# Half-size products in the gated linear unit, a split rotation, and two jobs opened at the start of an output stage

## The edit

1. The GLU's sixteen jobs (eight per block) run through `fast`, with a contraction of 1024: four matmuls per product and one weight block per job. Their activation quarters are summed once, at the start of the GLU.
2. The rotation: VectorE multiplies the bank by the cosine as soon as it is full, then ScalarE copies the swapped quarters and frees the bank. VectorE's multiplication by the sine and GpSimd's addition come in a step of their own, `rotate_end`, two yields later.
3. The output stages of the first two blocks run the first two products of the first two jobs before the rest of either. `s3`, the room for one of the weight sums, gets two places there.

```diff
--- before.py
+++ after.py
@@ -334,7 +334,7 @@
                 before_states = ExitStack()
                 lay[0]["outT"] = [regions[0][:, 4 * i + 4:4 * i + 8, :].rearrange("p k (h t) -> p (k h) t", h=2) for i in range(3)] + [
                     sb("outT0", [P, HT, 256], before_states)]
-                lay[0]["s3"] = Room([sb("s3_out0", [P, HT, P], before_states)])
+                lay[0]["s3"] = Room([sb(f"s3_out0{i}", [P, HT, P], before_states) for i in range(2)])
                 before_states.close()
             ssm_tiles(("Est", [PB, 2, 2, STEPS, GROUP]),
                       ("Bst", [PB, 2, 2, STEPS, GROUP]), ("Cst", [PB, 2, 2, 5, GROUP]), ("Em", [PB, 2, P]), ("Tm", [PB, P]))
@@ -357,7 +357,7 @@
             if l:
                 wide = ExitStack()
                 outT = sb("outT", [P, 4, HT, 256], wide)
-                m["outT"], m["s3"] = [outT[:, i, :, :] for i in range(4)], Room([sb("s3_out", [P, HT, P], wide)])
+                m["outT"], m["s3"] = [outT[:, i, :, :] for i in range(4)], Room([sb(f"s3_out{i}", [P, HT, P], wide) for i in range(2)])
                 wide.close()
             layer_mem.close()
             lay.append(m)
@@ -981,10 +981,13 @@
                     for name in ("rx", "ry"):
                         temps.take(name, l, h0, which, j)
 
-                def done(j):
+                def after(j, which=which):
+                    yield
+                    yield
+                    do("rotate_end", l, h0, which, j)
                     for name in ("rx", "ry"):
                         temps.give(name, l, h0, which, j)
-                yield from fast(split_job(l, (2 + which) * HALF + h0 * P, "rotate", h0, which, s3=lay[l]["s3_in"]), before=before, done=done)
+                yield from fast(split_job(l, (2 + which) * HALF + h0 * P, "rotate", h0, which, s3=lay[l]["s3_in"]), after, before=before)
 
         def value_products(l, h0):
             for h in (h0, h0 + 2):
@@ -1056,14 +1059,20 @@
         def glu(l):
             wg = d["w_glu"][l]
 
+            last = len(jobs) - 1
+            parts = Split(f"glu{l}", HT, lambda r, k, n: xTs[l][:, HT + HT // 2 * r + k:HT + HT // 2 * r + k + n, :], lambda k: [ssm_d.of("yT", l, k)],
+                          [pairs_of(hTs[l][:, 2 * i:2 * i + 2, :]) for i in range(4)], lambda: [full(last, 1)], {})
+            quarter(parts, 0, 4)
+            do("quarter_rest", parts, 0, 4)
+
             def y_dense(n0, use):
-                return Dense(wg, HT, n0, 256, False, lambda k: xTs[l][:, HT + k, :], lambda k: [ssm_d.of("yT", l, k)], use, (l, n0 % HALF // P))
+                return Dense(wg, HT, n0, 256, False, None, parts.ready, use, (l, n0 % HALF // P), parts, lay[l]["s3_in"])
             for n0 in range(0, HALF, 256):
                 for j in range(2):
                     temps.take("glu", l, n0 // P + j)
                     temps.take("z", l, n0 // P + j)
-                yield from dense(y_dense(HALF + n0, "glu_gate"))
-                yield from dense(y_dense(n0, "glu_out"))
+                yield from fast(y_dense(HALF + n0, "glu_gate"))
+                yield from fast(y_dense(n0, "glu_out"))
                 for j in range(2):
                     temps.give("z", l, n0 // P + j)
                     temps.give("glu", l, n0 // P + j)
@@ -1081,7 +1090,8 @@
                 do("o_store", j, k0)
 
         def add_gated(l, w, rhs, ready, parts=None, s3=None, late=()):
-            for n0 in range(0, D, 256):
+
+            def column(n0, late):
                 for j in range(2):
                     temps.take("old", l, n0 // P + j)
                     do("old_fetch", l, n0 // P + j)
@@ -1091,11 +1101,20 @@
                         sum_squares(l, n + j)
                     return leave(n + j - 3) if l == 2 and (n + j) % 4 == 3 else None
                 if parts:
-                    yield from fast(Dense(w, KT, n0, 256, False, rhs, ready, "residual", (l, n0 // P), parts, s3), after, () if n0 else late)
+                    yield from fast(Dense(w, KT, n0, 256, False, rhs, ready, "residual", (l, n0 // P), parts, s3), after, late)
                 else:
                     yield from dense(Dense(w, KT, n0, 256, False, rhs, ready, "residual", (l, n0 // P)), after)
                 for j in range(2):
                     temps.give("old", l, n0 // P + j)
+
+            columns = [column(n0, () if n0 else late) for n0 in range(0, D, 256)]
+            if l < 2:
+                for one in columns[0:2]:
+                    for n in range(2):
+                        next(one)
+                        yield
+            for one in columns:
+                yield from one
 
         def block_one(l):
             beside = beside_states(l)
@@ -2425,12 +2444,14 @@
 
             def rotate(jid, j, l, h0, which):
                 bank = banks.at(jid, j)
-                x, y = temps.at("rx", l, h0, which, j), temps.at("ry", l, h0, which, j)
                 dve.wait_ge(*att_d.of("rope"))
+                dve.wait_ge(*full(jid, j))
+                room(temps.clear("rx", l, h0, which, j))
+                dve.tensor_tensor(temps.at("rx", l, h0, which, j), bank[:, :], cosT[:, :], M).then_inc(*att_d.up("cosine", l, h0, which, j))
+
+            def rotate_end(l, h0, which, j):
+                y = temps.at("ry", l, h0, which, j)
                 dve.wait_ge(*att_a.of("swapped", l, h0, which, j))
-                room(temps.clear("rx", l, h0, which, j))
-                dve.tensor_tensor(x, bank[:, :], cosT[:, :], M).then_inc(*d_step.up())
-                banks.leave((jid, j), dve.mine())
                 dve.tensor_tensor(y, y, sinT[:, :], M).then_inc(*taken_d.up("qk", l, h0, which, j))
 
             def keep_v(jid, j, l, h0):
@@ -2818,7 +2839,7 @@
                          norm_roots=norm_roots, norm_scale=norm_scale, norm_final=norm_final, prm_turn=prm_turn, rope=rope, ada_sum=ada_sum, ada_total=ada_total, ada_out=ada_out, norm_square=norm_square,
                          keep_u=keep_u, c_turn=c_turn, ssm_params=ssm_params, c_power=c_power,
                          angle_turn=angle_turn, rotate_in=rotate_in, scan=scan, rotate_out=rotate_out, lags=lags,
-                         y_turn=y_turn, rotate=rotate, keep_v=keep_v, soften=soften, weigh=weigh, values=values,
+                         y_turn=y_turn, rotate=rotate, rotate_end=rotate_end, keep_v=keep_v, soften=soften, weigh=weigh, values=values,
                          head_out=head_out, glu_gate=glu_gate, glu_out=glu_out, residual=residual,
                          band=band_, band_rows=band_rows, gates=gates_, gate_sums=gate_sums, raw_clear=raw_clear, conv=conv, conv_rest=conv_rest, unit=unit, d_decay=d_decay,
                          d_beta=d_beta, d_kk=d_kk, d_kq=d_kq, d_kturn=d_kturn, d_vturn=d_vturn, d_open=d_open, d_first=d_first,
@@ -3136,11 +3157,12 @@
             def rotate(jid, j, l, h0, which):
                 bank, y = banks.at(jid, j), temps.at("ry", l, h0, which, j)
                 room(temps.clear("ry", l, h0, which, j))
-                act.wait_ge(*full(jid, j))
+                act.wait_ge(*att_d.of("cosine", l, h0, which, j))
                 for s in range(4):
                     a, z = 32 * s, 32 * (s ^ 1)
                     act.activation(y[z:z + 32, :], bank[a:a + 32, :], ACT.Copy).then_inc(
                         *(att_a.up("swapped", l, h0, which, j) if s == 3 else a_step.up()))
+                banks.leave((jid, j), act.mine())
 
             def two_constants():
                 room(passed("h2"))
@@ -3384,7 +3406,7 @@
                 pool.tensor_tensor(m["Tm"][:, :, :], ident.unsqueeze(1).broadcast_to([P, PB, P]), bc(m["prm"][:, 3, k * PB:(k + 1) * PB], P), M).then_inc(
                     *ssm_g.up("skip", l, k))
 
-            def rotate(jid, j, l, h0, which):
+            def rotate_end(l, h0, which, j):
                 dst, b = lay[l]["k" if which else "q"], (h0 // 2) % 2
                 room(passed("ssm", l))
                 if h0 >= 4:
@@ -3436,7 +3458,7 @@
                     pool.dma_start(band[:, h, :], bass.AP(band_dram.tensor, h * P * SW_W + 127, [[SW_W - 1, P], [1, 256]])).then_inc(
                         *band_in.landing())
 
-            steps = dict(vec_fetch=vec_fetch, ada_fetch=ada_fetch, powers=powers, angles=angles, bc_place=bc_place, lags=lags, rotate=rotate, band=band_,
+            steps = dict(vec_fetch=vec_fetch, ada_fetch=ada_fetch, powers=powers, angles=angles, bc_place=bc_place, lags=lags, rotate_end=rotate_end, band=band_,
                          d_qd=d_qd, oa_store=oa_store, oa_fetch=oa_fetch, v_fetch=v_fetch, band_fetch=band_fetch, fence=fence_of(pool))
             for kind, *a in plan:
                 if kind in steps:
```

## The computation

```python
for l in range(DEPTH):                       # DEPTH = 2
    mod = c_act @ w_ada[l] + b_ada[l]
    shift, scale, gate = jnp.split(mod, 3, axis=-1)
    h = rms_norm(x, norm_g[l]) * (1.0 + scale[:, None, :]) + shift[:, None, :]
    proj = h @ w_in[l]
    u, z_s, q, k, v, z_a = jnp.split(proj, splits, axis=-1)
    # s5_mixer: states, y = gelu(...), and then
    #   ab = y @ w_glu + b_glu                 (1024 -> 2048)
    #   out = ab[..., :1024] * sigmoid(ab[..., 1024:])
    y_s = s5_mixer(u, ...) * jax.nn.silu(z_s)
    q = apply_rope(q, cos, sin)   # [t1*cos - t2*sin, t2*cos + t1*sin]
    k = apply_rope(k, cos, sin)
    y_a = diff_attention(q, k, v, lam, sub_g[l], lambda_init) * jax.nn.silu(z_a)
    y = jnp.concatenate([y_s, y_a], axis=-1) @ w_out[l]
    x = x + gate[:, None, :] * y
```

## Where the time went without the edit

| what | value |
|---|---|
| median of 3 runs | 4110.71 us (4109.92 to 4111.05) |
| the profiled execution, its own time | 4109.78 us |
| span of its profile | 4107.6 us |
| mean granted TensorE clock | 0.987 |
| TensorE busy | 3971.8 us, 97% |
| VectorE busy | 2461.8 us, 60% |
| ScalarE busy | 899.9 us, 22% |
| GpSimd busy | 509.4 us, 12% |

### One profiled run, no edit

One profiled execution on the slowest core, in us unless ns is written; L12 is line 12 of the kernel. 1 busy time (PEld: TensorE's weight loads), 2 busy tenths in 40 slices (PEclk: granted clock), 3 DMA queues, 4 the chain that ended last, 5 costly groups with the idle time before them and its releaser, 6 DMA issues.

```text
span 4107.6 us, 46555 instructions
## 1 busy us (share of the span) xinstructions
PE 3971.8 (97%) x18296; PEld 3058.0 (74%) x18296; DVE 2461.8 (60%) x4446; ACT 899.9 (22%) x1643; POOL 509.4 (12%) x808
## 2 busy tenths in 40 slices
PE   6899999999999999999999999999999999999999
PEld 3565598755877556987558668888888888888888
DVE  5667657766763675677665446464645356766643
ACT  2222212232011322123421222121212123220000
POOL 0233211111121331111110000000000101100000
PEclk8999999999999999999999999999999999999999
DMA  9643334335652433443444342222222334434423
GB/s 331 208 134 118 118 129 129 121 122 161 187 168 66 132 120 104 148 138 113 140 159 131 125 112 62 67 72 67 72 67 65 114 95 137 134 104 139 133 98 108
DMA packets 382952, 508.01 MB, mean 124 GB/s; under 512 B 44828, under 2 KB 296079, under 8 KB 382223
## 3 DMA queue, kind: packets, MB, share of 16 engines
q1 hardware_dynamic: 300544, 344.36, 26.0%
q0 software_dynamic: 38480, 125.86, 9.9%
q10 hardware_dynamic: 43710, 34.83, 2.6%
HBM read 466.71 MB, written 38.27 MB: 123 GB/s over the span
## 4 chain that ended last, share of the span: by engine, by line
PE 81%; DVE 12%; ACT 4%; issue 2%; DMA 2%; ACTq 0%; DVEq 0%; SPq 0%
PE bank L108 79%; ACT tring L116 2%; PE bank L111 2%; DVE tring L129 2%; DVE tring L123 2%; DVE wring L123 1%; DMA side<-in_w_ada 1%; DVE bank L123 1%; DVE dring L123 1%; DVE sring L144 0%; DVE tring L126 0%; DVE region_b L123 0%; DVE dring L126 0%; DVE s_delta L123 0%; DVE s_in L123 0%
## 5 line engine op out<-in xcount | busy, mean ns | idle before, releaser
L108 PE MATMUL bank<-region_b,wring 128*128 128x256 f32 (+1 forms) x4416 | 1198.7, 425 | 6.8 <-ACT region_b L116 3.9
L108 PEld LDWEIGHTS bank<-region_b,wring 128*128 128x128 f32 x4416 | 828.8, 191 | 300.5 <-issue 205.6
L108 PE MATMUL bank<-region_a,wring 128*128 128x256 f32 (+1 forms) x3360 | 930.4, 430 | 7.1 <-DVE wring L123 7.1
L108 PEld LDWEIGHTS bank<-region_a,wring 128*128 128x128 f32 x3360 | 630.4, 191 | 242.3 <-issue 166.9
L123 DVE TENSOR_TENSOR tring<-bank,tring 128x256 f32<-128x256 f32 (+1 forms) x325 | 141.6, 436 | 436.5 <-PE bank L108 432.8
L116 ACT ACTIVATE tring<-bank 32x512 f32<-32x512 f32 (+2 forms) x341 | 177.8, 523 | 986.4 <-PE bank L108 556.9
L123 DVE TENSOR_TENSOR wring<-wring 128x1024 f32<-128x1024 f32 (+1 forms) x309 | 354.0, 1146 | 25.7 <-PE bank L108 14.4
L153 POOL DMA_DIRECT2D side<-in_w_ada x384 | 209.5, 546 | 1288.3 <-DVE tring L129 834.5
L129 DVE SCALAR_TENSOR_TENSOR tring<-side,cact,tring 128x512 f32<-128x512 f32 x360 | 293.1, 814 | 46.7 <-DMA side<-in_w_ada 8.3
L108 PE MATMUL bank<-wring,region_b 128*128 128x128 f32 (+2 forms) x896 | 216.0, 400 | 6.2 <-ACT region_b L116 6.2
L123 DVE TENSOR_TENSOR bank<-bank,tring 128x256 f32<-128x256 f32 (+1 forms) x309 | 159.8, 517 | 98.4 <-PE bank L108 94.6
(11 more groups left out here) (317 smaller groups left out, 4762.6 us busy)
## 6 DMA issues: line engine op xcount, KB each, us to landing
wring<-in_w_in SPq DMA_DIRECT2D x178, 1024.0 KB, 5.3
side<-in_w_ada POOLq DMA_DIRECT2D x384, 256.0 KB, 3.1
wring<-in_w_out SPq DMA_DIRECT2D x48, 1024.0 KB, 7.7
yaT<-in_w_ada SPq DMA_DIRECT2D x16, 1024.0 KB, 9.2
wring<-in_w_glu SPq DMA_DIRECT2D x16, 1024.0 KB, 7.5
tring<-x_saved SPq DMA_DIRECT2D x48, 256.0 KB, 3.0
gring<-in_w_ada POOLq DMA_DIRECT2D x43, 256.0 KB, 3.1
SS<-in_w_ada SPq DMA_DIRECT2D x8, 1024.0 KB, 9.6
```

What stands on the lines that cost most here:

```text
L108: return self.e.matmul(*a, **k) if self.e else self
```

## Expected

TensorE was taken to bound the kernel, with VectorE the limit beside attention from about 860 us. The terms, +30 - 26 - 8 - 7 = -11, were rounded to -13: 4098 us, between 4070 and 4130.

## Timing with the edit

Change in run time: +0.3%.

The changed kernel took 4121.15 us (median of 7 runs, 4118.72 to 4129.72) against 4109.92 us before (7 runs, 4104.91 to 4111.31). The ratio is 1.003, with a 95% interval of 1.0018 to 1.0042: slower by 11 us, where 13 us less was forecast. VectorE's busy time rose from 2461.8 to 2575.0 us; TensorE's fell from 3971.8 to 3951.0 us.

A forecast was written before the change was run, and what follows sets the result against it.

The forecast's parts named there:

- The saved TensorE time: GLU jobs: seven-product form takes 11.7 us of TensorE against 13.3 dense, saving 27 us for the 16 jobs, all lost again.
- The price of the GLU on VectorE: GLU beside attention: VectorE becomes the limit from about 860 us; 15 us slower per layer, 30 in all.
- the way to a slower kernel: GLU beside attention: in-order VectorE makes attention and folds wait for each other; about 20 us more per layer, 4138 us; slower 0.29.
- Modulation per filler step: GLU jobs: each of the seven steps carries one modulation sum of 0.79 us on VectorE.
- Attention did end earlier: Attention beside the GLU: some 27 steps need an estimated 4.2 us each of VectorE, against 5.1 us now.
- The rotation: From 600 to 860 us: VectorE's 25 us of waits for the swap shrink; 13 us gained per layer, 26 in all.
- Opening two jobs: Output stage: two opened jobs cover its 3.0 us wait for weight sums and some clock; 4 us per layer, 8 in all.
- the burst: At 1200 us: extra filler steps carry modulation forward, so the burst (POOL 11.71 us busy) shrinks; 7 us gained, once.

## Review

### Why the prediction was wrong

**The main cause.** Running the GLU as seven half-size products costs 57 us net: with the whole change but a dense GLU the kernel took 4064.24 us, with it 4121.15. TensorE's products are fewer, but VectorE's queue gets longer in the one stretch where attention needs it, and TensorE waits for it. Over both layers the stretch from the last attention product on the first half of the values to the start of the output stage took 356.0 us with dense GLU and 424.0 with the new one, 68 us more; some 10 us come back outside the stretches. These are the two stretches of the changed kernel, of the one with dense GLU, and of the one in the last step of the table below. The columns are time, PE, PEld, DVE, ACT, POOL, granted clock, DMA share and GB/s:

```profile
809.60:1030.40 220.80, 181.19 (x759) 137.94 (x758) 180.47 (x356) 57.52 (x126) 39.30 (x68) 0.92 0.48 153
1938.30:2141.50 203.20, 174.87 (x759) 134.98 (x758) 163.93 (x332) 57.31 (x126) 24.05 (x40) 0.95 0.41 130
```

```profile
813.10:991.10 178.00, 175.90 (x564) 93.46 (x563) 117.26 (x245) 65.30 (x126) 26.37 (x44) 1.00 0.48 154
1900.20:2078.20 178.00, 175.46 (x560) 93.13 (x559) 117.95 (x245) 65.31 (x126) 26.27 (x44) 1.00 0.48 154
```

```profile
809.70:988.60 178.90, 167.33 (x761) 131.21 (x760) 132.12 (x326) 60.33 (x128) 24.91 (x40) 0.99 0.46 148
1897.40:2076.50 179.10, 168.72 (x764) 132.55 (x763) 132.33 (x327) 60.66 (x129) 24.00 (x40) 0.99 0.46 147
```

TensorE stands idle for 67.9 of the 424.0 us, against 4.6 of 356.0 with dense GLU. And its busy time is not less but 4.7 us more, at a clock of 0.92 and 0.95. The causes, taken out of the changed kernel one after the other:

| taken out of the changed kernel | both stretches | whole kernel |
|---|---|---|
| nothing | 424.0 us | 4121.15 us |
| the doubled rate of modulation sums | 391.3 us | 4100.74 us |
| and seven eighths of the GLU's weight sums and folds | 370.4 us | 4080.54 us |
| and the half-length filler steps | 358.0 us | 4066.60 us |
| for comparison: dense GLU | 356.0 us | 4064.24 us |

The third and fourth kernels leave work out, so their output is another. So of the 68 us, 33 are the modulation sums, 21 the sums and folds, 12 the short steps, and 2 are left. The stretches are from one profiled execution each, and that of the second row ran at 4094.28 us, 6 us below its median. The whole kernel's steps of 20, 20 and 14 us rest on medians and are the safer sizes. The order matters: the last cut costs 10 us when it is made first.

**The saved TensorE time: it returned in part, and waits took its place.** The prediction took 27 us off for 28 products of 256 columns in place of 16 of 512. The changed kernel still takes 118 records in 25 us where nothing holds TensorE, so the arithmetic stands. But even with all three causes cut the kernel is 2 us above dense GLU, not 27 below. The rows above show where these 29 us are. TensorE was busy 336.05 us there and 351.36 with dense GLU, 15 us less and not 27. Its idle time was 22.0 us against 4.6, so 17 us of new waits took back what it had saved. The same matmuls took TensorE 356.06 us in the changed kernel, so that of the 66 us between the two 20 came as longer matmuls, at the lower clock, and 46 as idle time. What makes the remaining waits stays open. VectorE's quarter sums and the fixed part of its shortened instructions are candidates (a fold of 32 columns still took 0.19 us, one of 256 took 0.42), and no run separated them.

**The price of the GLU on VectorE: the step that failed.** The prediction saw the right engine and the right stretch, and priced the loss at 30 us net. It measured 57. It took 165 us per layer from the GLU's first product to the output stage: some 27 attention steps at 4.2 us, what VectorE would need with no gap, then some 27 products alone at 1.8 us, and 3 us for the quarter sums. The traces have 190 us in the first layer and 172 in the second, and 147 in both with dense GLU, which the prediction had at 150. The pace beside attention came out by luck. The half-size products ran there at 4.0 us each in the first layer and 3.9 in the second, but VectorE was busy only 84% and 85% of that, some 3.4 us per product, an estimate from the counts of records. Too much work was put on an engine that was taken to be always busy, and the two errors cancel. The failed part of the sum is what follows, 49 us by the forecast. About 32 of the 56 products of a layer were still to come when attention issued its last scores, and from there to the output stage's first weight sum it took 94 and 78 us; with dense GLU it was 45 and 44.

The assumption of a gapless VectorE did not hold while attention ran either. From 850 to 950 us the changed kernel's VectorE was busy 82.85 us of 100, and TensorE only 75.15, at a clock of 0.88; with dense GLU the figures are 62.46 and 100.00, at 1.00:

```profile
850.00:950.00 100.00, 75.15 (x297) 52.96 (x298) 82.85 (x193) 34.26 (x78) 16.78 (x30) 0.88 0.35 107
```

```profile
850.00:950.00 100.00, 100.00 (x280) 44.50 (x280) 62.46 (x149) 43.71 (x82) 13.56 (x24) 1.00 0.43 137
```

The two engines wait for each other in order long before either is full. The prediction had named this as the way to a slower kernel, at 20 us more per layer and with the smaller chance. Against its 165 us the layers took 25 and 7 us more. These lines of the changed kernel's timeline (start, duration, engine) show it once the attention is over:

```profile
993.45 0.54 POOL L153 DMA_DIRECT2D side<-in_w_ada  x1 [0.92 <-DVE tring L129]
...
994.62 1.89 PE L108 MATMUL bank<-region_b,wring 128*128 128x256 f32 x8
997.62 0.75 DVE L129 SCALAR_TENSOR_TENSOR tring<-side,cact,tring 128x512 f32<-128x512 f32 x1 [3.87 <-DMA side<-in_w_ada]
...
999.33 0.42 DVE L123 TENSOR_TENSOR tring<-bank,tring 128x256 f32<-128x256 f32 x1
999.66 0.42 DVE L123 TENSOR_TENSOR bank<-bank,tring 128x256 f32<-128x256 f32 x1
...
1000.14 3.78 PE L108 MATMUL bank<-region_b,s_in 128*128 128x256 f32 x8 [3.63 <-DVE bank L123]
```

VectorE stands 3.87 us before a modulation sum whose weights have not landed. The folds of the running job come behind it in its queue, and TensorE stands 3.63 us for them, though the product that they wait for had ended at 996.5 us. The Trainium skill ("TensorE: Matmul & The Clock Gate", the section "Architectural detail: the array is 16× 32×32, not 1× 128×128") states that the queues of ScalarE and VectorE are strict first in, first out; this timeline agrees.

**Modulation per filler step: counted as busy time only.** The prediction charged one sum of 0.79 us per product. Modulation sums carried at 1.75 times the rate cost 25 us beside dense products too (4089.65 against 4064.24 us), though VectorE was busy under 65% of each window from 850 to 1000 us. The first stretch holds 59 modulation sums then in place of 37, the second 36. From 820 to 1010 us VectorE waited 26.0 us for modulation weights, against 0.3 at the lower rate, with dense GLU in both. Both forms of the GLU pay about the same for it, 33 and 32 us over the two stretches. Most falls into the first layer: halving the rate shortened the changed kernel's first stretch by 25.4 us and its second by 7.3. In the second the list of modulation work ends inside the stretch; from 2100 us on GpSimd, which issues these transfers, is idle, and TensorE had 119 records in 25 us.

**Where the idle time lies.** Attention did end earlier, as the prediction had it: its last scores came at 936.6 us in the changed kernel and at 966.9 before. These lines are the changed kernel's and, below, those with dense GLU:

```profile
L108 PE MATMUL bank<-k,q x128: 272/482/1219, 604.5 to 936.6; 64*128 64x128 f32 x32, 64*128 64x256 f32 x32, 64*128 64x384 f32 x32, 64*128 64x512 f32 x32
```

```profile
L108 PE MATMUL bank<-k,q x128: 272/481/693, 608.1 to 946.2; 64*128 64x128 f32 x32, 64*128 64x256 f32 x32, 64*128 64x384 f32 x32, 64*128 64x512 f32 x32
```

Of the 67.9 us for which TensorE stands idle in both stretches, 50 lie before the last scores of attention and 18 behind them. The part behind them is long above all because so many products are left for it: in the second layer TensorE was busy 74.21 of its 78.40 us. In the first, where modulation sums were still in the queue, it was 80.01 of 93.80 us, at a clock of 0.92.

**The rotation: right in direction, under-priced.** It was to return 26 us, by VectorE's waits for the swap. Alone it returned 45: 4065.35 us against 4110.00. VectorE's waits for the swap, from 600 to 860 us, fell from 25.2 us to 3.5, and TensorE's waits there from 12.7 us to 3.0. The two stretches from the last attention product on the first half of the values to the output stage shortened as well, from 189.2 and 185.1 us to 178.0 each, which is 18 of the 45 us: they begin some 35 us before the GLU does, and there TensorE had been busy 20.54 us of 25 at a clock of 0.86 (at 825 us).

A kernel with the new GLU and the old rotation was not run. The 57 us are measured beside the new rotation and the 45 us beside a dense GLU, so each of the two sizes may hold a part of the other.

**Opening two jobs, and the burst: worth nothing.** 8 us were to come from the output stage's start. The opened jobs were worth 1 us, from 4065.35 to 4064.24, which the spread covers. They did take away the wait of 3.0 us for weight sums that they were meant for: from 985 to 1050 us TensorE waited 2.7 us with them and 7.8 without. The time was not won in the end. 7 us were to come from a shorter burst at the layer's end. The burst was read as modulation; by its rows only 4 of GpSimd's 17 instructions there are modulation transfers, and the others make the next layer's state-space operands. It stayed (15.10 us at 1225 us). The rotation and the opened jobs were to give 34 us together and gave 46. The GLU's new form, with the shorter burst that hung on its extra steps, was to cost 23 us and cost 57. That term alone turned the sign. The prediction's terms also add up to 11 us less, which it wrote as 13.

### What to carry to other kernels

A product form that trades matmuls for element-wise sums pays per job, not per multiplied row: halving the contraction halves what TensorE saves, while the folds stay the same. Before it goes where another chain shares VectorE's queue, ask what stands in front of what in that queue, and not only how busy it gets. In the kernel before, VectorE was busy 23.39 us of 25 from 675 us and TensorE hardly waited (24.59 us busy); with dense GLU and the faster modulation it was busy under 65%, and the kernel lost 25 us. Background work that is metered by loop steps changes its rate when the steps change length. Here that alone cost about 20 us, and one line took it back.

### What the runs showed of the hardware

VectorE's time per float32 instruction has a large fixed part. Weight sums of 512 columns took 0.69 us, folds of 256 took 0.42, the same folds on 32 columns 0.19: an eighth of the columns, but nearly half of the time. The Trainium skill ("VectorE: DVE Perf Modes", the section on the TRN2 errata) gives (N + 151) / 0.96 ns for a float32 `tensor_tensor` addition, measured there at N = 512 and 2048. An estimate by that page's formula for 512, 256 and 32 columns is 691, 424 and 191 ns. The rows agree, also for folds that read a result bank.

TensorE's granted clock was 0.81 to 0.93 of full speed in the four windows of 25 us from 850 to 950 us of the changed kernel, where TensorE was busy 17.27 to 20.11 us each and stood for up to 4.9 us at a time. With dense GLU it was busy through these windows, at 1.00. Full speed is the level of 2.4 GHz, and a mean below it lies between it and 1.2. Waits for VectorE cost more than their own length here: the matmuls of the two stretches took 356.06 us at clocks of 0.92 and 0.95, and 336.05 us at 0.99 in the kernel with less work on VectorE and longer filler steps.
